# The expert search in two parts, and the gate's products in the group norm

### Which function is being tuned?

```python
g = jax.nn.sigmoid(gl) @ g2
...
y = ((y - mu) * lax.rsqrt(var + GN_EPS)).reshape(B, S, RWKV_W)
y = y * lnx_w + lnx_b
return (y + bonus.reshape(B, S, RWKV_W)) * g
...
s = jnp.einsum('thpc,hpnc->thpn', q, sub_keys)
s1, i1 = lax.top_k(s[:, :, 0], PEER_TOPK)
s2, i2 = lax.top_k(s[:, :, 1], PEER_TOPK)
cand = (s1[..., :, None] + s2[..., None, :]).reshape(T, PEER_HEADS, PEER_TOPK * PEER_TOPK)
best, ci = lax.top_k(cand, PEER_TOPK)
e1 = jnp.take_along_axis(i1, ci // PEER_TOPK, axis=-1)
e2 = jnp.take_along_axis(i2, ci % PEER_TOPK, axis=-1)
expert = (e1 * N_KEYS + e2).reshape(T, PEER_HEADS * PEER_TOPK)
gate = jax.nn.softmax(best, axis=-1)
...
u = jnp.take(u_tab, ec, axis=0)
act = jax.nn.gelu(jnp.einsum('cd,ckd->ck', hc, u), approximate=False) * gc
vv = jnp.take(v_tab, ec, axis=0)
return jnp.einsum('ck,ckd->cd', act, vv)
```

### Which lines change?

The search of each head, until now 16 experts at once, is split. `first_keys` takes the eight best keys of each half and the eight best of their 64 sums, and `experts(h, 0)` turns these into eight expert numbers, for which the gathers may start; `later_keys`, `later_pairs` and `experts(h, 1)` find the other eight. GpSimd waits for a part before every 16th gather (eight experts of each table), and not before every 32nd. VectorE reads the scores from PSUM, and ScalarE's copy of them is gone. The gate's products leave the levels of chunk 4: half of them now stand behind the product for the mean of the group norm, half behind that for the variance. VectorE's two products with the gate stand within the norm's chain, and the load of query tile 3, whose memory holds the gate's weights, waits behind them, now after the loads of tiles 4 and 5 and before 6 and 7.

```diff
         hb = words(8192, 2048)
-        s1, s2 = words(10240, 512, P), words(10752, 512, P)
+        s2 = words(10752, 512, P)
         cand = words(11264, 512).rearrange("p (h a b) -> p h a b", h=2, a=16)
...
+        def score(l):
+            return ps[:, 6 + l // 2, l % 2 * P:l % 2 * P + P]
+
+
         def gather(e):
...
-            sp.wait_ge(att_pe, AFTER_PE["gate"])
-            load_tile(KD + 3)
-
             sp.wait_ge(x_ready, 50)
...
             load_tile(KD + 5)
+            sp.wait_ge(att_pe, AFTER_PE["gate"])
+            load_tile(KD + 3)
             sp.wait_ge(ym_ready, 2)
...
                 S_.activation(qT[:, h], ps[:, h, 0:T].rearrange("p (l t) -> p l t", l=2), ACT.Copy).then_inc(own_act, 1)
-                act.wait_ge(own_pe, OWN_PE[f"scores{h}"])
-                S_.activation(s1[:, 2 * h:2 * h + 2], ps[:, 6 + h, 0:T].rearrange("p (l n) -> p l n", n=P), ACT.Copy).then_inc(own_act, 1)
                 if h == 0:
...
                 table, j = gather(e)
-                if e in (0, SLOTS):
-                    pool.wait_ge(slots_ready, 1 + e // SLOTS)
+                if e % 16 == 0:
+                    pool.wait_ge(slots_ready, 1 + e // 16)
                 if e >= GATHERS:
...
                     link(V.tensor_tensor(bonus_gate, bv, per_channel("lnx_b", 8, TO), ALU.add))
-                if (g, l) == (4, 3):
-                    v.wait_ge(att_pe, AFTER_PE["gate"])
-                    product = ps[:, 7, 0:T].rearrange("p (c t) -> p c t", t=TO)
-                    V.tensor_tensor(gain_gate, product, per_channel("lnx_w", 8, TO), ALU.mult)
-                    V.tensor_tensor(bonus_gate, bonus_gate, product, ALU.mult).then_inc(att_dve, 1)
...
             rsqrt(r_y[:, 0:256], r_m[:, 0:256], r_s[:, 0:256], r_y[:, 0:256], None)
+            v.wait_ge(att_pe, AFTER_PE["gate"])
+            product = ps[:, 7, 0:T].rearrange("p (c t) -> p c t", t=TO)
+            V.tensor_tensor(gain_gate, product, per_channel("lnx_w", 8, TO), ALU.mult)
             link(V.tensor_tensor(flat(yr), flat(yr), r_y[:, 0:256], ALU.mult))
+            V.tensor_tensor(bonus_gate, bonus_gate, product, ALU.mult).then_inc(att_dve, 1)
+            link(V.tensor_tensor(yr, yr, gain_gate, ALU.mult))
             v.wait_ge(att_dve, AFTER_DVE["gates"])
-            link(V.tensor_tensor(yr, yr, gain_gate, ALU.mult))
             V.tensor_tensor(yo[:, 0:8], yr, bonus_gate, ALU.add).then_inc(yo_rwkv, 1)
...
-            def best_keys(h):
+            def first_keys(h):
                 halves_of = (2 * h, 2 * h + 1)
-                v.wait_ge(own_act, OWN_ACT[f"scores{h}"])
+                v.wait_ge(own_pe, OWN_PE[f"scores{h}"])
                 for l in halves_of:
-                    ins = V.max(topv[:, l, 0:8], s1[:, l])
+                    ins = V.max(topv[:, l, 0:8], score(l))
                 link(ins)
                 for l in halves_of:
-                    V.max_index(topi[:, l, 0:8], topv[:, l, 0:8], s1[:, l])
-                    ins = V.match_replace(s2[:, l], topv[:, l, 0:8], s1[:, l], LOWEST)
+                    V.max_index(topi[:, l, 0:8], topv[:, l, 0:8], score(l))
+                sums = cand2[:, h, 0:64]
+                link(V.tensor_tensor(sums.rearrange("p (a b) -> p a b", a=8), topv[:, 2 * h, 0:8].unsqueeze(2).to_broadcast([P, 8, 8]),
+                                     topv[:, 2 * h + 1, 0:8].unsqueeze(1).to_broadcast([P, 8, 8]), ALU.add))
+                V.tensor_copy(topif[:, 2 * h:2 * h + 2, 0:8], topi[:, 2 * h:2 * h + 2, 0:8])
+                link(V.max(best[:, h, 0:8], sums))
+                link(V.max_index(bi[:, h, 0:8], best[:, h, 0:8], sums))
+
+            def later_keys(h):
+                halves_of = (2 * h, 2 * h + 1)
+                for l in halves_of:
+                    ins = V.match_replace(s2[:, l], topv[:, l, 0:8], score(l), LOWEST)
                 link(ins)
...
-            def best_pairs(h):
-                V.tensor_copy(topif[:, 2 * h:2 * h + 2], topi[:, 2 * h:2 * h + 2])
+            def later_pairs(h):
+                V.tensor_copy(topif[:, 2 * h:2 * h + 2, 8:16], topi[:, 2 * h:2 * h + 2, 8:16])
                 link(V.tensor_tensor(cand[:, h], topv[:, 2 * h].unsqueeze(2).to_broadcast([P, 16, 16]), topv[:, 2 * h + 1].unsqueeze(1).to_broadcast([P, 16, 16]), ALU.add))
-                sums = cand[:, h].rearrange("p a b -> p (a b)")
-                link(V.max(best[:, h, 0:8], sums))
-                V.max_index(bi[:, h, 0:8], best[:, h, 0:8], sums)
-                link(V.match_replace(cand2[:, h], best[:, h, 0:8], sums, LOWEST))
+                link(V.match_replace(cand2[:, h], best[:, h, 0:8], cand[:, h].rearrange("p a b -> p (a b)"), LOWEST))
                 link(V.max(best[:, h, 8:16], cand2[:, h]))
...
-            def chosen_experts(h):
-                V.tensor_single_scalar(ab[:, 0, h], bi[:, h], 4, ALU.logical_shift_right)
-                link(V.tensor_single_scalar(ab[:, 1, h], bi[:, h], 15, ALU.bitwise_and))
-                link(V.tensor_copy(abf[:, :, h], ab[:, :, h]))
-                for e in range(2):
-                    link(V.tensor_tensor(big1[:, e], abf[:, e, h].unsqueeze(2).to_broadcast([P, 16, 16]), iota[:, 0:16].unsqueeze(1).to_broadcast([P, 16, 16]), ALU.is_equal))
-                    link(V.tensor_tensor(big2[:, e], big1[:, e], topif[:, 2 * h + e].unsqueeze(1).to_broadcast([P, 16, 16]), ALU.mult))
-                link(V.reduce_sum(keys12, big2, AX))
-                link(V.scalar_tensor_tensor(keys12[:, 0], keys12[:, 0], float(P), keys12[:, 1], ALU.mult, ALU.add))
-                V.tensor_copy(expert[:, 16 * h:16 * h + 16], keys12[:, 0]).then_inc(slots_ready, 1)
-                v.wait_ge(slots_ready, h + 1)
+            def experts(h, part):
+                width = 8 * (part + 1)
+                at = slice(8 * part, 8 * part + 8)
+                V.tensor_single_scalar(ab[:, 0, h, at], bi[:, h, at], 3 + part, ALU.logical_shift_right)
+                link(V.tensor_single_scalar(ab[:, 1, h, at], bi[:, h, at], width - 1, ALU.bitwise_and))
+                link(V.tensor_copy(abf[:, :, h, at], ab[:, :, h, at]))
+                one_hot, picked = big1[:, :, 0:8, 0:width], big2[:, :, 0:8, 0:width]
+                shape = [P, 2, 8, width]
+                link(V.tensor_tensor(one_hot, abf[:, :, h, at].unsqueeze(3).to_broadcast(shape), iota[:, 0:width].unsqueeze(1).unsqueeze(1).to_broadcast(shape), ALU.is_equal))
+                link(V.tensor_tensor(picked, one_hot, topif[:, 2 * h:2 * h + 2, 0:width].unsqueeze(2).to_broadcast(shape), ALU.mult))
+                link(V.reduce_sum(keys12[:, :, at], picked, AX))
+                link(V.scalar_tensor_tensor(keys12[:, 0, at], keys12[:, 0, at], float(P), keys12[:, 1, at], ALU.mult, ALU.add))
+                V.tensor_copy(expert[:, 16 * h + 8 * part:16 * h + 8 * part + 8], keys12[:, 0, at]).then_inc(slots_ready, 1)
+                v.wait_ge(slots_ready, 2 * h + part + 1)
...
-            best_keys(0)
-            best_pairs(0)
-            chosen_experts(0)
+            first_keys(0)
+            experts(0, 0)
+            later_keys(0)
+            later_pairs(0)
+            experts(0, 1)
             gate_exponents(0)
...
                     if j == 4:
-                        best_keys(1)
+                        first_keys(1)
+                        experts(1, 0)
                     if j == 5:
-                        best_pairs(1)
+                        later_keys(1)
+                        later_pairs(1)
                     if j == 6:
-                        chosen_experts(1)
+                        experts(1, 1)
                 v.wait_ge(gelu_done, b + 1)
...
                     out_tile(2 * l + 1)
-                if g == 4 and l < 4:
-                    if l == 0:
-                        pe.wait_ge(lin_ready, 2)
-                        pe.wait_ge(lora_in, 64)
-                        pe.wait_ge(vt_copied, 2 * g + 2)
-                    for c in (2 * l, 2 * l + 1):
-                        for k in range(2):
-                            ins = mm(ps[:, 7, c * TO:(c + 1) * TO], gate_w[k][:, c], go[:, k], start=k == 0, stop=k == 1)
-                    if l == 3:
-                        ins.then_inc(att_pe, 1)
                 if (g, l) == (2, 3):
...
                     pe.wait_ge(xa_copied, 1)
-                if g == 4:
-                    pe.wait_ge(att_dve, AFTER_DVE["gates"])
                 if g == 0:
...
+            def gate_products(first):
+                for c in range(first, first + 4):
+                    for k in range(2):
+                        ins = mm(ps[:, 7, c * TO:(c + 1) * TO], gate_w[k][:, c], go[:, k], start=k == 0, stop=k == 1)
+                return ins
+
             pe.wait_ge(y_dve, 2)
             mm(ps[:, 4, 0:256], blockones, flat(yr), start=True, stop=True).then_inc(y_pe, 1)
+            pe.wait_ge(lin_ready, 2)
+            pe.wait_ge(lora_in, 64)
+            gate_products(0)
             pe.wait_ge(y_act, 1)
```

(3 more changed lines are left out.)

### What did one profiled run look like?

One profiled execution on the slowest core, in us unless ns is written; L12 is line 12 of the kernel. 1 busy time (PEld: TensorE's weight loads), 2 busy tenths in 40 slices (PEclk: granted clock), 3 DMA queues, 4 the chain that ended last, 5 costly groups with the idle time before them and its releaser, 6 DMA issues.

```text
span 1642.2 us, 32621 instructions; the slowest of 8 cores (1624.5 to 1642.2 us)
## 1 busy us (share of the span) xinstructions
PE 1436.7 (87%) x14270; PEld 1194.0 (73%) x14270; DVE 940.5 (57%) x1374; ACT 658.6 (40%) x918; POOL 155.0 (9%) x157
## 2 busy tenths in 40 slices
PE   7999999999999999999999999999997878713223
PEld 6888888888888888888888888877686767300000
DVE  4556687666556556555545545667776643344443
ACT  4444654445555555544444444466432322200000
POOL 0000000220000000000000000000011111034332
PEclk9999999999999999999999999999998997855555
DMA  7976665777777777676679886866860265699997
GB/s 207 255 200 180 167 173 147 214 201 197 201 206 200 200 205 197 202 205 203 198 212 281 245 248 203 269 199 192 271 221 8 93 205 191 222 327 338 336 338 304
DMA packets 83375, 355.55 MB, mean 217 GB/s; under 512 B 9248, under 2 KB 9632, under 8 KB 70560
## 3 DMA queue, kind: packets, MB, share of 16 engines
q1 hardware_dynamic: 72720, 282.12, 58.3%
q0 software_dynamic: 9216, 67.11, 11.8%
q10 hardware_dynamic: 1296, 4.21, 0.9%
HBM read 353.15 MB, written 0.26 MB: 215 GB/s over the span
## 4 chain that ended last, share of the span: by engine, by line
PE 77%; DMA 10%; DVE 8%; issue 2%; ACT 2%; POOL 1%; SPq 0%; POOLq 0%; ACTq 0%; DVEq 0%
PE ps L1609 21%; PE ps L1611 21%; PE ps L1610 21%; DMA arena<-in_u_tab,arena 6%; DMA arena<-in_v_tab,arena 3%; PE ps L1932 2%; PE ps L1858 2%; DMA wring<-in_w_in 1%; DVE arena L1533 1%; DVE sring L873 1%; POOL arena L856 1%; PE ps L1607 1%; DVE arena L1413 1%; PE ps L2063 1%; PE ps L1717 1%
## 5 line engine op out<-in xcount | busy, mean ns | idle before, releaser
L873 DVE TENSOR_TENSOR sring<-wring,sring 128x1024 bf16<-128x1024 f32 x418 | 510.7, 1227 | 458.8 <-ACT sring L531 458.3
L531 ACT ACTIVATE sring<-wring 128x1024 bf16<-128x1024 f32 x418 | 438.0, 1052 | 389.3 <-PE ps L1611 359.8
L1609 PE MATMUL ps<-hbuf,sring 128*128 128x256 bf16 x2064 | 562.9, 273 | 4.0 <-DVE aux L1224 2.5
L1610 PE MATMUL ps<-hbuf,sring 128*128 128x256 bf16 x2064 | 562.6, 273 | 0.0
L1611 PE MATMUL ps<-hbuf,sring 128*128 128x256 bf16 x2064 | 562.6, 273 | 0.0
L1609 PE MATMUL ps<-arena,sring 128*128 128x256 bf16 x1280 | 348.9, 273 | 0.0
L1610 PE MATMUL ps<-arena,sring 128*128 128x256 bf16 x1280 | 348.9, 273 | 0.0
L1611 PE MATMUL ps<-arena,sring 128*128 128x256 bf16 x1280 | 348.9, 273 | 0.0
L1609 PEld LDWEIGHTS ps<-hbuf,sring 128*128 128x128 bf16 x2064 | 201.9, 98 | 44.9 <-issue 13.8
L1610 PEld LDWEIGHTS ps<-hbuf,sring 128*128 128x128 bf16 x2064 | 202.0, 98 | 23.4
L1611 PEld LDWEIGHTS ps<-hbuf,sring 128*128 128x128 bf16 x2064 | 201.9, 98 | 23.4
(11 more groups left out here) (409 smaller groups left out, 1162.1 us busy)
## 6 DMA issues: line engine op xcount, KB each, us to landing
wring<-in_w_in SPq DMA_DIRECT2D x136, 512.0 KB, 5.1
wring<-in_mlp_in SPq DMA_DIRECT2D x128, 512.0 KB, 4.6
wring<-in_mlp_out SPq DMA_DIRECT2D x128, 512.0 KB, 4.6
arena<-in_w_narrow SPq DMA_DIRECT2D x36, 512.0 KB, 7.3
wring<-in_w_out SPq DMA_DIRECT2D x32, 512.0 KB, 4.8
arena<-in_w_tail SPq DMA_DIRECT2D x11, 1024.0 KB, 7.5
wring<-in_w_tail SPq DMA_DIRECT2D x6, 1024.0 KB, 9.6
hbuf<-in_w_tail SPq DMA_DIRECT2D x6, 1024.0 KB, 10.2
```

What stands on the lines that cost most here:

```text
L531: S_.activation(sv[:, n % RING, 0], wv[:, n % RING], ACT.Copy).then_inc(hi_done, 1)
L873: V.tensor_tensor(sv[:, n % RING, 1], wv[:, n % RING], sv[:, n % RING, 0], ALU.subtract).then_inc(lo_done, 1)
L1609: mm(out, sv[:, b % RING, 0, k], hi(kt)[:, at], start=first, stop=False)
L1610: mm(out, sv[:, b % RING, 0, k], lo(kt)[:, at], start=False, stop=False)
```

### How long did it take before?

| what | before |
|---|---|
| time, median of 3 runs | 1643.21 us (1641.18 to 1644.49) |
| profiled execution, its own time | 1643.97 us |
| span of the slowest core (core 2) in it | 1642.2 us |
| spans of the eight cores | 1624.5 to 1642.2 us |
| busy over the span: TensorE, VectorE, ScalarE, GpSimd | 87%, 57%, 40%, 9% |
| DMA share from 1424 to 1436 us, 1452 to 1500 us | 0.01, 0.99 |
| group norm: product for the mean L2008, for the variance L2010 | from 1392.87 and 1395.51 us, 1.22 us each |
| last VectorE step of the norm L1454; first output tile | from 1399.98 us; from 1400.46 us |
| first query tile; scores of h = 0 copied by ScalarE (L792) | from 1413.29 us; from 1424.62 us, 0.38 us |
| search step over 256 numbers, over 16 (VectorE) | 0.42 us, 0.17 us |

### Did it help?

The edit hardly moved the run time (-0.49%).

The kernel with the change takes 1634.3 us in the median of 5 runs (1632.59 to 1637.45) against 1643.21 us: ratio 0.9951 on record, 95% interval 0.9939 to 0.9963. The profiled execution took 1634.98 us; the span of its slowest core, core 1, is 1633.2 us, the spans of the eight lie between 1622.5 and 1633.2 us. In the experiments some executions were longer because two or more cores ran at a lower granted clock (0.77 to 0.92 over the span, against 0.92 to 0.94), so means there are over the executions under 1646 us, whose number is given, while the ratios with their intervals hold some of up to 1660 us as well.

What follows compares the result with a forecast made beforehand. A serial chain up to the first gather, then the DMA engines, were taken to set the end: 1643.2 - 5.5 (search) - 2.0 (gate, net) = 1635.7 us, range 1630.5 to 1640.5.

Steps and rivals of the forecast that it cites:

- The search: 5.5 us sooner to the first gather: Search before the first gather: some 4.0 us of steps against 9.2, and ScalarE's 0.38 us copy gone, so issued 5.5 us earlier.
- The DMA engines are idle at that time: Ahead of the gathers: the DMA engines were taken as idle when the earlier first gather is issued.
- nothing is given back: At the gathers: the second eight experts are needed only after 16 gathers, some 50 us later, so the 5.5 us stay.
- Each core's stream taken for itself: Gathers to the end: DMA engines busy 0.98 at 343 GB/s; an earlier first gather should bring the end forward by as much.
- The gate: 4.8 us gained in the last chunk of the recurrence: Gate's products leaving chunk 4: 5.36 us on the chain, partly filling waits for VectorE, so 4.8 us counted as gained.
- 3.3 us lost in the group norm: Gate's products in the group norm: 4.6 us lost at clock 0.50, 1.5 at full clock; 3.3 us taken.
- The 0.5 us counted for the output and query tiles: Output tiles after the norm: denser work may raise the clock, for which only 0.5 us was counted.
- the net of the gate: Moving the gate's products from the recurrence into the group norm: net gain 2.0 us.

### Why was the prediction nearly right in its sum, and where its steps missed?

The main cause of the measured 8.9 us (1643.21 to 1634.3 us) is the earlier first gather: the search in two parts issues it 5.4 us sooner behind the first maximum, and the DMA engines' pause ahead of the gathers goes. With the split search alone the kernel took 1634.7 us against 1639.8 on the same chip, 5.1 us less. With the whole change, and only the first gather held back until the second eight experts were known, it was 3.4 us faster than the kernel before, where the whole change is 8.4 us faster; the gate's products moved alone are worth 2.9. So whatever else the split does is worth 0.5 us, less than the uncertainty of 1.6.

- **The search: 5.5 us sooner to the first gather.** Right, by the lengths of steps over 256, 128 and 16 numbers. From the first maximum to the first gather passed 4.7 us instead of 10.1 in the mean of the cores. With ScalarE's copy ahead of the maximum, which the 5.5 us included, it is 5.8.

- **"The DMA engines are idle at that time", so "nothing is given back".** The first half failed. They were idle in the kernel before (share 0.01 from 1424 to 1436 us on its slowest core). With the change, the loads of query tiles 3, 6 and 7 wait for the gate's products in the norm, and the seven loads behind them end later, while the gathers begin earlier: from 1400 to 1440 us every core's share was 0.96 to 1.02 in each 10 us. The first dot product came 8.2 to 9.3 us behind the first gather instead of 6.7, and from the first gather to the end passed 211.3 to 214.1 us instead of 210.1, so 1.3 to 4.0 us went back. The two profiles of the same kernel differ by that much. The wait of the first rows is not itself the loss: with the loads of tiles 6 and 7 put ahead of the wait for the gate it was back at 6.7 us, and the time was 1631.1 against 1631.4 us. Part of the loss may be no effect of the change: a pair of neighbouring cores took less time behind its first gathers the further apart they lay (207.2 us at 17.8 us apart, 212.9 at 3.2), and the pairs happened to lie 9.6 us apart before and 3.9 to 5.3 after. How much is left to the late loads stays open.

- **Each core's stream taken for itself, of fixed length behind its first gather.** Cores share: core 3 moved 427 GB/s while its neighbour, core 2, paused, and 335 when core 2 gathered too. A pause was therefore not all waste, and filling it can gain less than its length. With the eight cores' bytes up to 1440 us counted and divided by 2720 GB/s, five variants of the change should gain 7.3, 4.5, 2.3, 2.8 and 9.0 us; over all executions they gained 7.6, 5.5, 2.3, 2.5 and 9.1, and in the profiles that were counted 9.0, 5.5, 4.0, 3.6 and 10.7. The fixed length does as well on those profiles (10.2, 6.5, 4.0, 4.9 and 11.1 us) and misses the first profile of the changed kernel by 4.1 us, the bytes by 0.6. No run separates the two: with the last two tile loads of each core left out, 2.5 to 6 us more should have been gained, and it was 1.2, within the uncertainty. So sharing between neighbours is seen, and that the chip's bytes set the end is argued.

- **The gate: 4.8 us gained in the last chunk of the recurrence.** The size holds. The levels became 2.8 us shorter and the stretch behind them 1.5 (19.1 to 16.3 and 7.8 to 6.3 us in the mean), 4.3 in all. The 5.36 us of the slowest core's chain were partly its low clock (products of 1.50 and 1.84 us a level); at full clock a level's cost 1.01.

- **3.3 us lost in the group norm.** This term was mis-sized: 0.6 us were lost (7.2 to 7.8 us), 0.4 to 0.9 with the other runs. A half of the products was priced at 3.7 us, from the slowest core at a clock of 0.50. In fact the first half took 1.87 us on all eight cores. The norm's granted clock was 0.84 on the slowest core and 0.66 to 1.00 on the eight, against 0.50 to 0.82 before. On seven cores the second half took 1.87 to 2.32 us and ended ahead of VectorE's inverse root, so that it held nothing. On core 5, at 0.67, it took 3.46 us and VectorE waited 1.07 us; the norm lasted 9.0 us there and 7.6 on the others. So the forecast price came true, in part, on one core of eight (two and three in two other profiles with the gate moved). The row behind the forecast, 7.00 busy of 13.00 us, also took in the products ahead of the norm; in the norm itself TensorE was busy 2.44 of 7.55 us. The 0.5 us counted for the output and query tiles are within what the runs show there (23.2 us before, 22.3 to 24.2 in the kernels with the gate moved).

So the net of the gate on the path up to the first gather was nearer 4 us than the 2.0 forecast, and what went back behind the first gather took its place: that the sum of 1635.7 us came within 1.4 us of the measured 1634.3 is partly luck, two wrong terms of opposite sign. With the gate moved alone the time fell by 2.9 us (plus or minus 1.1).

### What carries over to other kernels?

Where the end is a saturated DMA stream, ask first what the engines do just ahead of it, in the changed kernel and not in the old one. Count the bytes moved by a given time over all cores that share a memory beside the microseconds by which one core's first transfer comes sooner, and compare cores whose neighbours start equally far off. An early part of a result is worth having when it can start that stream in a pause; here, once the pause was filled, moving 2 MB of loads ahead brought nothing measurable (0.3 us). And a price taken at a low clock should be taken on several cores: with the products in the norm's waits most cores were granted more clock, and one in eight still paid the low price.

### What did the runs show of the hardware that I had not expected?

- A core gathered at 427 GB/s while its neighbour moved 1 GB/s, and at 335 when both gathered; the eight together moved 2692 to 2726 GB/s from 1440 to 1600 us in all seven profiles.
- The granted clock of the group norm (some 7 us) was 0.69 and 0.70 in the mean of the eight cores in the two kernels without the gate's products there, and 0.80 to 0.91 in the five profiles with 32 matmuls of 128x32 in its waits. TensorE's two levels are 1.2 and 2.4 GHz, and a half of the products took 1.87 us at the higher and 3.46 at a mostly lower one.
- Two searches for the eight largest of 128 numbers took 0.50 us from PSUM and 0.49 us from SBUF, so that ScalarE's copy of 0.38 us ahead of them bought the search nothing.
- On three of the eight cores after, TensorE stood 1.55 us in the middle of chunk 4 with nothing that it waited for in the profile (from 1365.97 us on core 1), and on two cores before, 1.48 and 2.82 us; what holds it is not known from these traces.
